# Feed-forward loop by token halves, with the row factors of the first half made one stage earlier

### What does this kernel compute?

```python
def _rmsnorm(x, gain):
    y = x * lax.rsqrt(jnp.mean(x * x, axis=-1, keepdims=True) + RMS_EPS)
    return y * gain
...
def _swiglu(h, w_gate, w_up, w_down):
    return (jax.nn.silu(h @ w_gate) * (h @ w_up)) @ w_down
...
x = x + g1[:, None, :] * _hybrid_mixer(h, ...)          # output projection: phase4
h = _modulate(_rmsnorm(x, norm2_gain[l]), sh2, sc2)     # phase5, entry
x = x + g2[:, None, :] * _swiglu(h, w_gate[l], w_up[l], w_down[l])
return _modulate(_rmsnorm(x, final_gain), sh_f, sc_f)
```

### Which lines change?

The loop over a round's four units now goes through both m of the first token half, then both m of the second; before, both halves of m 0 and then both of m 1. The eight transposing steps of the second half move on PE behind the first two units of the first round, which is taken out of PE's loop for this. The row factors `rstd2` of the first four token tiles are computed on POOL in phase4; those of the other four stay in phase5, and POOL's memset of 2048 columns moves behind the first weight splits. On ACT the rounding of the first weights (`w_hi(0, m)`) changes place: m 0 ahead of the first eviction, m 1 behind the eighth. ACT's and DVE's loops over rounds still start behind all 16 steps.

```diff
@@ -1356,6 +1356,8 @@
         ygr = k.sem("y_gated_ready")
         x1r = k.sem("x1_ready")
         s2 = k.sem("ss2_ready")
+        v2 = k.sem("ss2_early_scaled")
+        rs2 = k.sem("rstd2_early")
         xb = A["x"][0].rearrange("(i p) d -> i p d", p=P)
         NY = 2 * NT
 
@@ -1406,6 +1408,10 @@
                 pool.wait_ge(var, 1)
                 pool.tensor_tensor(rc[:, 0:NT], rc[:, 0:NT], g.nhalf[:], ALU.pow)
                 pool.tensor_tensor(rc[:, NT:2 * NT], rc[:, NT:2 * NT], g.nhalf[:], ALU.pow).then_inc(rsd, 1)
+                pool.wait_ge(s2, 4)
+                pool.tensor_scalar(g.rstd2[:, 0:4], g.ss2[:, 0:4], 1.0 / D, EPS, ALU.mult, ALU.add).then_inc(v2, 1)
+                pool.wait_ge(v2, 1)
+                pool.tensor_tensor(g.rstd2[:, 0:4], g.rstd2[:, 0:4], g.nhalf[:, 0:4], ALU.pow).then_inc(rs2, 1)
 
             @block.tensor
             def _(pe):
@@ -1543,8 +1549,6 @@
         dl = sbuf(nc, ctx, "wd_lo", [P, MC, D], F32R)
         sg = sbuf(nc, ctx, "silu_gate", [P, 2, HALF])
         af = sbuf(nc, ctx, "act_full", [P, 2, HALF])
-        ssv = sbuf(nc, ctx, "ssv2", [P, NT])
-        rstd = sbuf(nc, ctx, "rstd2", [P, NT])
         ssf = sbuf(nc, ctx, "ssf", [P, NT])
         rf = sbuf(nc, ctx, "rstdf", [P, NT])
         mfin = sbuf(nc, ctx, "mod_acc_final", [P, 4, HALF])
@@ -1653,7 +1657,7 @@
                 def w_hi(it, m):
 
                     act.wait_ge(wr_loaded[m], it * 32 + 32)
-                    act.wait_ge(gu, it * UN + (2 * m + 2))
+                    act.wait_ge(gu, it * UN + (m + 3))
                     act.activation(wh[:, m], wr[:, m], ACT.Copy).then_inc(whr, 1)
 
                 def gate(it, u):
@@ -1667,13 +1671,16 @@
                     act.activation(dh[:], dr[:], ACT.Copy).then_inc(dhr, 1)
 
 
-                act.wait_ge(rs, 1)
                 for h in range(2):
+                    if h == 1:
+                        act.wait_ge(rs, 1)
                     for b in range(4):
                         i = 4 * h + b
                         if h == 1:
                             act.wait_ge(tr, KD)
-                        act.activation(xh[:, b], g.x1[:, i], ACT.Copy, scale=rstd[:, i:i + 1]).then_inc(xhr, 1)
+                        act.activation(xh[:, b], g.x1[:, i], ACT.Copy, scale=g.rstd2[:, i:i + 1]).then_inc(xhr, 1)
+                    if h == 0:
+                        w_hi(0, 0)
                     for t in range(KD):
                         n = KD * h + t
                         act.wait_ge(tr, n + 1)
@@ -1681,15 +1688,15 @@
                             act.wait_ge(lor, n - 1)
                         act.activation(sg[:, n % 2], ps_d[:, n % 4], ACT.Identity, bias=g.b2[:, t:t + 1],
                                        scale=g.a2[:, t:t + 1]).then_inc(hfr, 1)
-                        if n in (2, 4):
-                            w_hi(0, n // 2 - 1)
+                    if h == 0:
+                        w_hi(0, 1)
                 act.wait_ge(lor, 2 * KD)
                 with act.Fori(0, NCH - 1) as it:
                     gate(it, 0)
                     d_hi(it)
                     gate(it, 1)
+                    gate(it, 2)
                     w_hi(it + 1, 0)
-                    gate(it, 2)
                     gate(it, 3)
                     w_hi(it + 1, 1)
                 gate(NCH - 1, 0)
@@ -1707,10 +1714,9 @@
             def _(pool):
                 pool.sem_inc(wlr, MC)
                 pool.sem_inc(dlr, 1)
-                pool.memset(mfin[:], 0.0).then_inc(fmd, 1)
-                pool.tensor_scalar(ssv[:], g.ss2[:], 1.0 / D, EPS, ALU.mult, ALU.add).then_inc(ssn, 1)
+                pool.tensor_scalar(g.rstd2[:, 4:NT], g.ss2[:, 4:NT], 1.0 / D, EPS, ALU.mult, ALU.add).then_inc(ssn, 1)
                 pool.wait_ge(ssn, 1)
-                pool.tensor_tensor(rstd[:], ssv[:], g.nhalf[:], ALU.pow).then_inc(rs, 1)
+                pool.tensor_tensor(g.rstd2[:, 4:NT], g.rstd2[:, 4:NT], g.nhalf[:, 4:NT], ALU.pow).then_inc(rs, 1)
 
                 def w_lo(it, m):
                     pool.wait_ge(whr, it * MC + (m + 1))
@@ -1730,6 +1736,7 @@
 
                 for m in range(MC):
                     w_lo(0, m)
+                pool.memset(mfin[:], 0.0).then_inc(fmd, 1)
                 with pool.Fori(0, NCH - 1) as it:
                     d_lo(it)
                     for m in range(MC):
@@ -1750,7 +1757,7 @@
             def _(pe):
                 pe.sem_inc(gu, 4)
                 pe.sem_inc(dm, ND)
-                for n in range(2 * KD):
+                def transposes(n):
                     h, t = n // KD, n % KD
                     pe.wait_ge(xhr, 4 * h + 4)
                     if n >= 4:
@@ -1758,14 +1765,11 @@
                     for b in range(4):
                         m = pe.transpose(ps_d[:, n % 4, P * b:P * b + P], xh[:, b, P * t:P * t + P], g.ident[:])
                     m.then_inc(tr, 1)
-                pe.wait_ge(lor, KD)
 
                 def gate_up(it, u):
-                    m, h = u // 2, u % 2
+                    h, m = u // MC, u % MC
                     if h == 0:
                         pe.wait_ge(wlr, it * MC + (m + 1 + MC))
-                    if u == 1:
-                        pe.wait_ge(lor, 2 * KD)
                     pe.wait_ge(gat, it * UN + (u + 1))
                     for j, ps in ((0, ps_g), (1, ps_u)):
                         for t in range(KD):
@@ -1779,7 +1783,7 @@
                     for n in range(ND):
                         i, c = n // 2, n % 2
                         if n % NT == 0:
-                            pe.wait_ge(alr, it * UN + (3 + n // NT + 2))
+                            pe.wait_ge(alr, it * UN + (MC * (n // NT) + MC + 2))
                         pe.wait_ge(add, it * ND + (n + 1))
                         for m in range(MC):
                             for x, w in ((ah, dh), (ah, dl), (al, dh)):
@@ -1787,7 +1791,18 @@
                                                  start=(m == 0 and x is ah and w is dh), stop=(m == MC - 1 and x is al))
                         last.then_inc(dm, 1)
 
-                with pe.Fori(0, NCH - 1) as it:
+                for n in range(KD):
+                    transposes(n)
+                pe.wait_ge(lor, KD)
+                for u in range(MC):
+                    gate_up(0, u)
+                for n in range(KD, 2 * KD):
+                    transposes(n)
+                pe.wait_ge(lor, 2 * KD)
+                for u in range(MC, UN):
+                    gate_up(0, u)
+                down(0)
+                with pe.Fori(1, NCH - 1) as it:
                     for u in range(UN):
                         gate_up(it, u)
                     down(it)
@@ -1902,6 +1917,7 @@
         g.a2 = sbuf(nc, ctx, "a2", [P, KD])
         g.b2 = sbuf(nc, ctx, "b2", [P, KD])
         g.ss2 = sbuf(nc, ctx, "ss2", [P, NT])
+        g.rstd2 = sbuf(nc, ctx, "rstd2", [P, NT])
         with ExitStack() as co:
             right = lambda name, shape, dt=F32: co.enter_context(nc.sbuf_tensor(name, shape, dt, side="right"))
             early = right("mod_acc_early", [P, 4, 512])
```

### What did one profiled run look like?

The page is one execution under the profiler, slowest core; times in us unless marked ns, Lnnn a source line. Parts: engine busy times, 40 slices in busy tenths (PEclk is TensorE's granted clock), DMA queues, the critical chain, the costliest instruction groups (busy, mean ns, idle before and its releaser), DMA issues. The chain is left out here.

```text
span 1699.1 us, 19047 instructions
## 1 busy us (share of the span) xinstructions
PE 1441.8 (85%) x6481; PEld 1167.8 (69%) x6481; DVE 873.0 (51%) x1422; ACT 617.9 (36%) x1047; POOL 566.9 (33%) x536
## 2 busy tenths in 40 slices
PE   1579999883777768885996799999999999999996
PEld 1456887762666646663885688888888888888874
DVE  5646588894767756664344632433433333423326
ACT  4325666622777756765224401111111011021002
POOL 1142443462335435666001322222132132131114
PEclk9789899995988889988798899999999999999998
DMA  7371134335432223220402222122131132211102
GB/s 298 118 209 42 50 111 136 114 127 125 100 87 63 50 81 108 85 62 19 168 1 81 56 68 68 44 86 68 31 99 62 37 99 62 56 49 50 37 0 99
DMA packets 105947, 140.35 MB, mean 83 GB/s; under 512 B 6394, under 2 KB 72036, under 8 KB 105764
## 3 DMA queue, kind: packets, MB, share of 16 engines
q1 hardware_dynamic: 105892, 139.68, 27.0%
HBM read 115.28 MB, written 20.97 MB: 80 GB/s over the span
## 5 line engine op out<-in xcount | busy, mean ns | idle before, releaser
L1839 DVE TENSOR_TENSOR act_full<-silu_gate,ps_up 128x512 f32<-128x512 f32 x44 | 30.2, 687 | 363.0 <-ACT silu_gate L1662 363.0
L1719 POOL TENSOR_TENSOR wgu_lo<-wgu_raw,wgu_hi 128x512 fp32r<-128x512 f32 x88 | 121.5, 1410 | 215.4 <-ACT wgu_hi L1657 215.4
L1856 DVE TENSOR_TENSOR x<-ps_down,x 128x512 f32<-128x512 f32 x176 | 119.3, 689 | 92.4 <-PE ps_down L1786 92.4
L1727 POOL TENSOR_TENSOR wd_lo<-wd_raw,wd_hi 128x512 fp32r<-128x512 f32 x44 | 60.0, 1394 | 311.9 <-ACT wd_hi L1667 311.9
L1662 ACT ACTIVATE silu_gate<-ps_gate 128x512 f32<-128x512 f32 x44 | 26.4, 599 | 322.9 <-PE ps_up L1773 322.8
L1786 PE MATMUL ps_down<-wd_hi,act_hi 128*128 128x512 f32 x352 | 139.9, 397 | 2.7 <-DVE x L1856 2.7
L1786 PE MATMUL ps_down<-wd_lo,act_hi 128*128 128x512 f32 x352 | 139.6, 397 | 0.0
L1786 PE MATMUL ps_down<-wd_hi,act_lo 128*128 128x512 f32 x352 | 139.4, 396 | 0.0
L1773 PE MATMUL ps_gate<-h2T_hi,wgu_hi 128*128 128x512 f32 x352 | 137.7, 391 | 0.0
L1773 PE MATMUL ps_gate<-h2T_hi,wgu_lo 128*128 128x512 f32 x352 | 137.1, 389 | 0.0
L1773 PE MATMUL ps_up<-h2T_hi,wgu_lo 128*128 128x512 f32 x352 | 137.0, 389 | 0.0
(11 more groups left out here) (271 smaller groups left out, 3377.1 us busy)
## 6 DMA issues: line engine op xcount, KB each, us to landing
wgu_raw<-in_w_gate_dram SPq DMA_DIRECT2D x22, 512.0 KB, 4.6
wgu_raw<-in_w_up_dram SPq DMA_DIRECT2D x22, 512.0 KB, 5.9
wd_raw<-in_w_down_dram SPq DMA_DIRECT2D x11, 1024.0 KB, 5.5
win_raw<-in_w_in_dram SPq DMA_DIRECT2D x20, 512.0 KB, 4.4
wm<-in_w_mod_dram SPq DMA_DIRECT2D x4, 2048.0 KB, 11.4
score<-in_w_mod_dram SPq DMA_DIRECT2D x8, 1024.0 KB, 8.5
scr_qkv<-proj_hi SPq DMA_DIRECT2D x16, 512.0 KB, 2.6
scr_qkv<-proj_lo SPq DMA_DIRECT2D x16, 512.0 KB, 3.0
```

The costliest lines, as they stand in the source:

```text
L1719: last = pool.tensor_tensor(wl[:, m, j, t:t + 4], wr[:, m, j, t:t + 4], wh[:, m, j, t:t + 4].bitcast(F32), ALU.subtract)
L1727: last = pool.tensor_tensor(dl[:, m, half(c)], dr[:, m, half(c)], dh[:, m, half(c)].bitcast(F32), ALU.subtract)
L1839: dve.tensor_tensor(af[:, u % 2], sg[:, u % 2], ps_u[:, u % 2], ALU.mult).then_inc(gat, 1)
L1856: dve.tensor_tensor(g.x1[:, i, half(c)], ps_d[:, n % 4], g.x1[:, i, half(c)], ALU.add).then_inc(add, 1)
```

### What were the times without the change?

| what | before |
|---|---|
| time, median of 3 runs (lowest to highest) | 1700.97 us (1699.02 to 1701.22) |
| the profiled execution: its time, its span | 1700.89 us, 1699.1 us |
| PE busy over the span | 1441.8 us (85%) |
| last projection matmul of phase4 starts (group of 4) | 913.05 us |
| first ACT work of phase5 starts | 921.97 us |
| first transposes start, first half / second half | 926.29 / 946.61 us |
| steps of the second half on DVE begin every | 1.06 us |
| first gate-up matmul starts | 952.21 us |
| silu of units 2, 3 and 4 starts on ACT | 974.36, 985.24, 996.13 us |
| PE idle from 915 us to the end, by releaser | 25.2 us xhat (2 waits), 1.3 us silu_gate, 2.7 us x |
| PE busy in 1100 to 1600 us | 500.00 of 500.00 us, granted clock 1.00 |

### What happened to the run time?

Change in run time: +0.29%.

The changed kernel takes 1706.99 us (median of 20 runs, 1701.84 to 1712.52), the kernel before 1700.93 us (20 runs, 1696.38 to 1707.31). The ratio is 1.0029 with a 95% interval of 1.0018 to 1.0040, so 4.9 us more (3.1 to 6.8).

The account below looks back on a forecast made before the run. PE was taken to have no gap from 952.2 us on, so only the entry of phase5 counted: 1700.97 + 0.6 net + 4.4 for cold restarts, about 1706, taken as 1705.5 us, range 1701.0 to 1708.0 us.

Parts of the forecast that it names:

- The first unit starts 12.7 us earlier: Entry of phase5: factors no longer wait for memset and pow, two slow and six quick split steps end near 939.5 us.
- The third unit waits 13.3 us: Middle of the first round: PE idles about 13.3 us for eight steps, silu, wd_raw scaling and product; net +0.6 us.
- Each pair of units restarts cold, 2.2 us each: PE's clock in the first round: units restart after idle stretches of 5 and 8 us, each losing about 2.2 us, +4.4 us.
- Later rounds keep PE full in the new order too: Rounds after the first: PE stays full in the new unit order, so no term was added for them.
- One restart may stay warm: First round's two clock restarts: one may lose nothing, so 1705.5 us was taken instead of about 1706.

### Why the prediction came close, and which step missed

The prediction was 1705.5 us, in a range of 1701.0 to 1708.0 us; the median came out at 1706.99 us. The main cause of the loss: the first unit no longer waits for the second half's transposes and starts 13.34 us earlier, but the steps of that half (transposes, evictions on ACT, splits on DVE), whose last splits before ran under the first unit, became a gap of 13.06 us on PE before the third unit. That cancels the gain, and two cold starts of the clock (2.28 and 2.38 us) and 0.88 us in the later rounds come on top. The changed kernel takes 1.0029 times the time of before (1.0018 to 1.0040), and 5.26 us more by the profile from the first weight load of the feed-forward stage to the end. The sentences in bold are the steps of the prediction.

- **The first unit starts 12.7 us earlier**, because the row factors are ready on entry and one weight rounding and split leave the path. Measured 13.34 us. The first half's last split ends 20.85 us after the load of the stage's first weights is issued instead of 27.72, which is 6.87 us of it; the other 6.47 us come from the unit no longer standing behind the second half's transposes. The weight load had landed 6.2 us after its issue, where 6.5 had been estimated; two steps were slow and six quick, as taken.
- **The third unit waits 13.3 us**: transposes, eight steps on DVE at 1.06 us, then ACT's table load and silu, DVE's scaling of the down weights, and the first unit's product. Measured 13.06 us, in two profiled executions; the table load and silu ran beside the scaling of the down weights (2.35 us) and added nothing of their own. Putting the first unit's silu and product ahead of the steps cut the gap to 10.15 us and the stage by 3.47 us. Putting all transposes back in front of the units, with the early factors kept, removed the gap; that kernel took 0.9986 times the time before (0.9970 to 1.0002) and 1.63 us less by the profile.
- **Each pair of units restarts cold, 2.2 us each.** Measured 2.28 and 2.38 us. With extra transposes to fill both idle stretches both pairs started at a granted clock of 1.00, and the stage fell by 4.74 us, at the same gap. That kernel's timed runs (1.0022, 1.0005 to 1.0040) didn't show the whole saving. With the first unit's early product and the extra transposes together the timed runs showed the whole of what the profiles have: 1700.30 us against 1708.12 us for the changed kernel on the same chip, and a stage of 778.90 us against 786.33.
- **"Later rounds keep PE full in the new order too"** is the step that missed. PE is full, but the term wasn't zero: a round takes 65.95 us instead of 65.87, and from the fourth unit's silu to the end it is 703.85 us instead of 702.97. The order of the units isn't the reason: with that order alone a round took 65.87 us and the whole kernel 1.0003 times the time (0.9991 to 1.0016). The time lies in the down projection, whose 96 matmuls take 22.40 us a round instead of 22.31 (also in the first, which stands ahead of the loop). All six profiles of kernels with the first round taken out of PE's loop had 703.82 to 703.93 us here, and the two without had 702.97 and 703.07. Those kernels also share the early factors, the moved memset and a small tile more that is allocated ahead of this stage's tiles, and no run separates these, so the cause stays open.
- **"One restart may stay warm"**, which took half a microsecond off the forecast: neither did.

The sum was 5.0 us and the profile has 5.26. Each term was within 0.9 us, but that the errors nearly cancel, the rounds' 0.88 us against the 0.64 us more that the entry gained and the 0.24 us less of the gap, is luck. The greatest chance, 0.63, had gone to slower by more than 0.2%; measured were 0.29%, though the interval begins at 0.18%. The median moved by 6.06 us (1700.93 to 1706.99 us) and lies near the upper end of the stated 1701.0 to 1708.0 us. The stages ahead of the change differ from one execution to the next by more than the effect: their end lay between 913.24 and 925.40 us in eight profiles, so the 0.8 us between the medians' difference and the profiles' says nothing.

On the clock, the rows come first: in the changed kernel PE's last transposes ended near 964.2 us, the granted clock was 0.50 by 968 us, and after work began at 971.92 us it reached 1.00 near 977 us. The Trainium skill, "TensorE: Matmul & The Clock Gate", section "What's actually happening", says that "the default state is throttled, and activity releases the throttle". The traces agree, and with the two idle stretches filled by transposes of an identity, whose results nothing reads, both pairs of units started at 1.00: the activity needs no use.

### What carries over to other kernels?

Splits that run under full work of the busiest engine cost it nothing; moving their whole stage between two pieces of that work to start the first one sooner handed the gain back here, almost to the microsecond (13.3 against 13.1). Before moving such a stage, follow what else is queued behind it on the other engines: here the product of a finished unit, with a 2.35 us scaling of weights ahead of it, stood behind it in DVE's program order and added 2.9 us. The early factors without the move did better: that kernel took 0.9986 times the time before (0.9970 to 1.0002). And count a cold start for each new idle stretch of TensorE, or keep work under it.

### What did the runs show of the hardware?

- DVE's split, 0.69 us alone, took 1.63 us beside POOL's subtractions of the weights, and its rounding 1.48 us instead of 0.42. In this kernel that made two of the eight steps 2 us longer each. POOL paid less: four subtractions took 5.75 us beside DVE and 5.01 us alone. The Trainium skill, "SBUF — State Buffer", section "SBUF: two separate sides", calls the port pair that the two engines share "an exclusive lock, not a bandwidth split". The trace agrees in that the cost isn't shared evenly: the four DVE instructions there lost 3.5 us on 2.2 us of work, POOL's four 0.7 us on 5.0 us. Whether each instruction held the pair to its end these rows don't show. The rows of DVE and POOL in the changed kernel:

```profile
925.22 1.48 DVE L1827 CAST h2T_hi<-silu_gate 128x512 fp32r<-128x512 f32 x1
926.74 1.63 DVE L1829 TENSOR_TENSOR h2T_lo<-silu_gate,h2T_hi 128x512 fp32r<-128x512 f32 x1
...
922.08 5.75 POOL L1725 TENSOR_TENSOR wgu_lo<-wgu_raw,wgu_hi 128x512 fp32r<-128x512 f32 x4 [6.69 <-ACT wgu_hi L1661]
935.37 5.01 POOL L1725 TENSOR_TENSOR wgu_lo<-wgu_raw,wgu_hi 128x512 fp32r<-128x512 f32 x4 [7.54 <-ACT wgu_hi L1661]
```

- The same 96 down-projection matmuls, back to back at a granted clock of 1.00, took 22.31 us in two kernels and 22.40 us in four others. The two were the kernel before and the one with the new order of units alone. In the changed kernel the first round, ahead of PE's loop, took the longer time as well. The cause wasn't isolated.
- The stages ahead of phase5 ended up to 12 us apart in single executions. Counting from an event at the entry of the changed stage brought the two profiles of the changed kernel to 786.40 and 786.33 us.
